# A convolution of VectorE moved in front of the copy of the attention values

## Chip, cores and metric

One NeuronCore of a Trainium2 chip runs the whole kernel. The metric is the device time of one execution in microseconds. Engines are called by their short names: PE (matrix engine), DVE (vector), ACT (scalar), POOL (GpSimd), SP (the queue that issues most transfers).

## What is computed

One layer of a hybrid streaming encoder on 1152 tokens (1024 of a prompt, 8 x 16 of samples), model width 1024, all in float32:

```python
h, gb, gc, q, k, v, g_conv, g_attn = split(rms_norm(x) @ w_in)
u  = gc * h
y_c = gb * causal_conv3(u)            # y = w0*u[t-2] + w1*u[t-1] + w2*u[t]
y_a = sliding_window_attention(rms_norm(q), rms_norm(k), v, sinks)
x  = x + (sigmoid(g_conv) * y_c + sigmoid(g_attn) * y_a) @ w_out
x  = x + (silu(rms_norm(x) @ w_gate) * (rms_norm(x) @ w_up)) @ w_down
```

The outputs are y for prompt and samples, the last keys and values, and the last two rows of u (the new state of the convolution). Window 128 rounded to chunks of 64, 16 heads of 64, 4 key heads.

## The kernel before

Every float32 product is made from three matmuls (high and low parts of weights and of activations, PASSES). The span has four stages: values, queries and keys (to about 189 us), the attention stage (189 to 523 us), late columns of the input projection with the output projection, and the feed-forward part to the end.

The change lies in the attention stage. It is a loop of 2 x 8 x 3 = 48 **slots**; slot z = 24i + 3t + u handles head group i, block t of 128 tokens, and part u (u = 0 and 1: four heads each of the prompt; u = 2: the samples). The last values of a slot are finished one slot later. Beside the attention PE computes 18 feature **tiles** of 128 columns of w_in (TILES; n = 0 to 17), each in three **groups of tokens** g = 0, 1, 2 of 384 columns. A tile's kind says what it is: 0 is h, 1 is gc, 2 is gb, 3 and 4 are gates. Each slot does one (n, g) unit, eight k-steps of three matmuls: units_of(z) gives n and g by end_slot, which is 3n + g.

PE's order in slot z: s1 (scores of z, L2126), four k-steps of the tile, s2 (eight transposes of the probabilities of z-1, L2174; waits p_ready of ACT), four k-steps, s3 (probabilities times values of z-1, L2192 or, behind a slot of samples, L2197; waits pt_ready of DVE). `feature_group` is L2201 to L2213.

DVE's order in slot z (L1563 to L1587):

- softmax_bias: the maxima of the scores (L1442), two small operations on them (L1444, L1447). ACT's exponentials (L1037, L1040) wait for them.
- out_transposed (L1430): the values copy, which brings the transposed probabilities of z-1 from PSUM to SBUF for s3; 128 x 1024 elements, or 128 x 256 behind a slot of samples. Where u = 2, after_s0 (L1422) follows.
- denominator (L1454, L1457), for which ACT's scaling (L1044) waits; it gives p_ready.
- conv (L1470 to L1493) where the unit of slot z-1 was of kind 1: three steps over the group's columns, step 0 a tensor_scalar (L1485), steps 1 and 2 a scalar_tensor_tensor (L1487), each but the first behind a wait for the step before it (conv_step). In the third group (g = 2) every step is two instructions, 256 columns of the prompt and 128 of samples, and two small copies of the tail (L1491, L1492) follow. Kind 1 are tiles 1, 5, 11 and 15, so that conv stands in slots 4, 5, 6; 16, 17, 18; 34, 35, 36; 46, 47; and once behind the loop (L1589).
- unit: the product of the tile of slot z with what is in branch (L1510, L1512 or L1519), which frees the PSUM bank.

POOL's order in this stage (L825 to L842): once in three slots it stages the queries and keys of the next block (L738, L742, L748, L754, L760, L769) and splits the next weight slab in four operations (L665); for i = 1 it adds parts of sums t1 (L809) in between, and in the last block all eight of t2 (L820, L822) one behind another.

Behind the loop DVE makes the last values copy, the last conv, and three sums (L1540, L1545) before unit(16, 0) (L1519).

Of the kernel before, what the change touches and what calls it, by code (L numbers as in the profile page):

```python
# [62 lines left out]
TILES = [(0, jj, kind) for jj in range(2) for kind in range(4)] + [(0, jj, 4) for jj in range(2)] + \  # L63
# [6 lines left out]

STEPS = 8
SLOTS = 3 * STEPS
PER_SLOT = 8
MIDDLE = 4


def end_slot(n, g):

    return (24 * n + 8 * g + 7) // PER_SLOT


def units_of(z):

    return [(n, g) for n in range(len(TILES)) for g in range(3) if end_slot(n, g) == z and z < 2 * SLOTS]


def slab_after(z):

    return [n + 2 for n in range(len(TILES) - 2) if end_slot(n, 2) + 1 == z and z <= 2 * SLOTS]


INSIDE = 2 * SLOTS * PER_SLOT // 24

PASSES = ((0, 0), (0, 1), (1, 0))

# [139 lines left out]
def build(nc, io):  # L235
    ctx = ExitStack()
    with ctx:
# [1112 lines left out]
        def _(dve):  # L1350
# [57 lines left out]
            for w in range(6):  # L1408
                a, g = divmod(w, 3)
                head_scale((g, w % 2), w, kT[:, a, P + g * G:P + (g + 1) * G], knw[:, :])  # L1410
            def query_scale(i, j, g):

                head_scale((g, (3 * j + g) % 2), 3 * (Q_FEAT + 4 * i + j) + g, O[:, 4 * i + j, g * G:(g + 1) * G])
# [4 lines left out]
            def after_s0(i, t):  # L1418

                q, par = STEPS * i + t, t % 2  # L1420
                dve.wait_ge(s0_done, q + 1)
                dve.tensor_scalar(ks[:, par, :], banks[:, 7, P:2 * P], qnw[:, :], None, ALU.mult).then_inc(s0_used, 1)  # L1422

            def out_transposed(i, t, u):

                z = SLOTS * i + 3 * t + u
                dve.wait_ge(s2_done, z + 1)
                n = 4 * P if u < 2 else P
                dst = PT[:, :, :, :].rearrange("p k h q -> p k (h q)")[:, :, 0:n]
                dve.tensor_copy(dst, banks[:, 5:7, 0:n]).then_inc(pt_ready, 1)  # L1430

            def softmax_bias(i, t, u):
                z, par = SLOTS * i + 3 * t + u, t % 2
                n = 4 if u < 2 else 1
                if u < 2:
                    sink = sinkb[:, bass.ds(8 * i, 8)].rearrange("p (s j) -> p s j", s=2)[:, :, 2 * u:2 * u + 2]
                    st = [soft[:, k, 0:4].rearrange("p (s j) -> p s j", s=2) for k in range(4)]
                else:
                    sink = sinkS[:, bass.ds(i, 1)]
                    st = [soft[:, k, 0:1] for k in range(4)]  # L1440
                dve.wait_ge(s1_done, z + 1)
                dve.tensor_reduce(soft[:, 0, 0:n], scores[:, 0:n, :], AX_X, ALU.max, negate=True).then_inc(soft_done, 1)  # L1442
                dve.wait_ge(soft_done, 5 * z + 1)
                dve.scalar_tensor_tensor(out=st[2], in0=sink, scalar=-1.0, in1=st[0], op0=ALU.mult, op1=ALU.min)\  # L1444
                    .then_inc(soft_done, 1)
                dve.wait_ge(soft_done, 5 * z + 2)
                dve.tensor_tensor(st[3], st[2], sink, ALU.add).then_inc(soft_done, 1)  # L1447
# [11 lines left out]
            def u_parts(g):  # L1459

                lo, hi = g * G, min((g + 1) * G, SEQ)
                return lo, hi

            def sample_view(buf, off):
                return buf[:, UP0:UW].rearrange("p (b c) -> p b c", b=DEC_B)[:, :, off:off + DEC_T]

            def sample_cols(a):
                return a[:, SEQ:TOK].rearrange("p (b c) -> p b c", b=DEC_B)

            def conv(i, jj, g):  # L1470

                lo, hi = u_parts(g)
                base = 18 * i + 3 * (3 * jj + g)
                n = TILES.index((i, jj, 1))
                dve.wait_ge(bank_free[LAST_BANKS[g] if n == len(TILES) - 1 else g], PAIR_FEAT + n + 1)
                for k in range(3):
                    w = cwT[:, k, bass.ds(2 * i + jj, 1)]
                    if k:
                        dve.wait_ge(conv_step, base + k)
                    parts = [(A[:, jj, lo:hi], U[:, lo + k:hi + k])]  # L1480
                    if g == 2:
                        parts.append((sample_cols(A[:, jj, :]), sample_view(U, k)))
                    for y, src in parts:
                        if k == 0:
                            ins = dve.tensor_scalar(y, src, w, None, ALU.mult)  # L1485
                        else:
                            ins = dve.scalar_tensor_tensor(out=y, in0=src, scalar=w, in1=y, op0=ALU.mult, op1=ALU.add)  # L1487
                    ins.then_inc(conv_step, 1)
                if g == 2:
                    j = bass.ds(2 * i + jj, 1)  # L1490
                    dve.tensor_copy(tails[:, j, 0:2].rearrange("p a r -> p (a r)"), U[:, UP0 - 2:UP0])  # L1491
                    dve.tensor_copy(tails[:, j, 2:].rearrange("p a (b r) -> p (a b) r", r=2),  # L1492
                                    sample_view(U, 2)[:, :, DEC_T - 2:DEC_T]).then_inc(tail_step, 1)  # L1493
# [69 lines left out]
            for i in range(2):  # L1563
                for t in range(STEPS):
                    for u in range(3):
                        z = SLOTS * i + 3 * t + u
                        softmax_bias(i, t, u)
                        if z == 0:
                            dve.wait_ge(kt_ready, 1)
                            dve.tensor_copy(kout[:, :, :].rearrange("p t c -> p (t c)"), banks[:, 5, :]).then_inc(kout_done, 1)  # L1570
                            after_s0(0, 0)
                        else:
                            bi, bz = divmod(z - 1, SLOTS)
                            out_transposed(bi, *divmod(bz, 3))
                        if u == 2 and (i, t) != (1, STEPS - 1):
                            after_s0(*divmod(STEPS * i + t + 1, STEPS))
                        denominator(i, t, u)
                        if z == 0:
                            query_scale(1, 3, 2)
                        for n, g in units_of(z - 1):  # L1580
                            if TILES[n][2] == 1:
                                conv(*TILES[n][0:2], g)
                            if TILES[n][2] >= 3:
                                unit(n, g)
                        for n, g in units_of(z):
                            if TILES[n][2] < 3:
                                unit(n, g)  # L1587
# [382 lines left out]
            for p in range(2):  # L1970
                last = NCH - 1
# [43 lines left out]
        def _(pe):  # L2015
# [199 lines left out]
            groups = [(n, g, kt) for n in range(len(TILES)) for g in range(NG) for kt in range(KT)]  # L2215
            for i in range(2):
                for t in range(STEPS):
                    for u in range(3):
                        z = SLOTS * i + 3 * t + u
                        bi, bz = divmod(z - 1, SLOTS)  # L2220
                        before = (bi, bz // 3, bz % 3)
                        s1(i, t, u)
                        following = divmod(STEPS * i + t + 1, STEPS)
                        for k, group in enumerate(groups[z * PER_SLOT:(z + 1) * PER_SLOT]):
                            if z == 0 and k == 1:
                                head_sums(1, 3 * PAIR_FEAT - 1)
                            if k == MIDDLE:
                                if z == 1:
                                    pe.wait_ge(kout_done, 1)
                                    pe.wait_ge(h_sd, 3 * PAIR_FEAT)  # L2230
                                if z:
                                    s2(*before)
                                else:
                                    s0(0, 0)
                                if u == 2 and following[0] < 2:
                                    s0(*following)
                            feature_group(*group)
                        if z:
                            used = STEPS * i + t + 2 if u == 2 and following[0] < 2 else 1 if z == 1 else None
                            s3(*before, used)  # L2240
            for k, group in enumerate(groups[2 * SLOTS * PER_SLOT:]):
                if k == 0:
                    s2(1, STEPS - 1, 2)
                if k == 4:
                    s3(1, STEPS - 1, 2)
                feature_group(*group)
# [265 lines left out]
```

## Time and profile before

| | |
|---|---|
| runs shown | 1660.37, 1660.65, 1661.24 us (median 1660.65) |
| the profiled execution | 1661.15 us, of which the span from first to last instruction is 1659.3 us |
| PE busy | 1641.2 us, 99% |
| DVE, POOL, ACT busy | 1041.4, 972.5, 726.4 us (63, 59, 44%) |
| granted clock of PE, mean | 1.000 |

All rows come from the one profiled execution. Times are microseconds from the start of the span. A row of the timeline gives start, duration, engine, line, operation, what it writes and reads, its form, how many like instructions are merged, and in brackets the idle time before it with what ended it. Matmuls overlap, and their ends are modelled, so that starts of PE say more than durations.

### The profile page before, as it was taken

Reading aid. Unit: us, or ns where it says so; the run is one execution under the profiler, and the core shown is the slowest. Engines: PE = TensorE matmul, PEld = TensorE weight load, DVE = VectorE, ACT = ScalarE, POOL = GpSimd, SP = SyncE. Lnnn points to the kernel's source line nnn. Section 1 sums busy time; section 2 is a strip of 40 time slices with the busy share of each in tenths; the row PEclk is TensorE's granted clock in tenths of the full one; section 3 lists DMA queues with packets and bytes.
Section 4 is the critical chain, followed back from the end, with each engine's and each line's share of the span. In section 5 each row is a group of like instructions: output and inputs, shape, how many; then the busy total and the mean of one; then the engine's idle time right before and its main releaser. Section 6 shows DMA issues by size and latency. Waiting matters only on the chain.

```text
span 1659.3 us, 28301 instructions
## 1 busy us (share of the span) xinstructions
PE 1641.2 (99%) x10775; PEld 1535.3 (93%) x10775; DVE 1041.4 (63%) x1602; ACT 726.4 (44%) x1635; POOL 972.5 (59%) x873
## 2 busy tenths in 40 slices
PE   7999999999999999999999999999999999999999
PEld 7999889998899999999889899999989999999998
DVE  6466664655659664475676767667687555555555
ACT  6333566666664313223155544544444433333331
POOL 3544533445554544443359978878878666666662
PEclk9999999999999999999999999999999999999999
DMA  5211111111110111114121333333233222222222
GB/s 180 49 39 38 48 33 33 33 33 33 41 38 13 52 52 52 52 45 159 53 90 51 105 113 95 98 113 102 91 130 104 84 77 89 77 80 86 87 79 76
DMA packets 124834, 120.44 MB, mean 73 GB/s; under 512 B 24218, under 2 KB 106430, under 8 KB 124704
## 3 DMA queue, kind: packets, MB, share of 16 engines
q1 hardware_dynamic: 119136, 115.89, 22.3%
q10 hardware_dynamic: 4896, 2.36, 0.5%
q8 instruction: 84, 1.38, 0.3%
q0 software_dynamic: 672, 0.43, 0.1%
q14 instruction: 46, 0.38, 0.1%
HBM read 113.34 MB, written 5.32 MB: 72 GB/s over the span
## 4 chain that ended last, share of the span: by engine, by line
PE 64%; DVE 2%; POOL 1%; issue 0%; ACT 0%; DVEq 0%; ACTq 0%
PE banks L2381 29%; PE banks L2442 15%; PE banks L2269 14%; PE banks L2319 5%; PE banks L2209 1%; PE banks L2464 1%; POOL ring_a L863 1%; PE banks L2358 0%; DVE act L1613 0%; DVE w_sums L1804 0%; DVE O L1659 0%; POOL ring_o L863 0%; DVE gate L1939 0%; DVE xc_full L1826 0%; POOL w_lo L658 0%
## 5 line engine op out<-in xcount | busy, mean ns | idle before, releaser
L2381 PE MATMUL banks<-xc_hi,ring_a 128*128 128x256 f32 (+1 forms) x1200 | 248.2, 296 | 0.6 <-POOL ring_a L863 0.6
L863 POOL TENSOR_TENSOR ring_a<-raw_f,ring_a 128x512 fp32r<-128x512 f32 x133 | 191.2, 1450 | 19.4 <-ACT ring_a L1232 18.4
L2381 PEld LDWEIGHTS banks<-xc_hi,ring_a 128*128 128x128 f32 x1200 | 196.6, 190 | 1.4 <-issue 1.0
L2381 PE MATMUL banks<-xc_lo,ring_a 128*128 128x256 f32 (+1 forms) x600 | 177.7, 296 | 0.0
L2209 PE MATMUL banks<-x_hi,w_hi 128*128 128x384 f32 x432 | 154.0, 356 | 0.3 <-DVE branch L1519 0.3
L1964 DVE TENSOR_TENSOR X<-banks,X 128x512 f32<-128x512 f32 x190 | 123.2, 683 | 36.4 <-PE banks L2442 36.2
L2209 PE MATMUL banks<-x_hi,w_lo 128*128 128x384 f32 x432 | 145.2, 336 | 0.0
L2209 PE MATMUL banks<-x_lo,w_hi 128*128 128x384 f32 x432 | 145.1, 336 | 0.0
L2269 PE MATMUL banks<-x_hi,late_ring 128*128 128x288 f32 x704 | 143.6, 295 | 0.0
L665 POOL TENSOR_TENSOR w_lo<-w_raw,w_hi 128x256 fp32r<-128x256 f32 x72 | 52.1, 756 | 147.2 <-ACT w_hi L916 147.2
L2381 PE MATMUL banks<-xc_hi,ring_o 128*128 128x256 f32 (+1 forms) x640 | 134.7, 296 | 0.0
L2442 PE MATMUL banks<-ring_a,h_act 128*128 128x512 f32 x570 | 133.3, 391 | 1.0 <-DVE X L1964 0.6
L2442 PEld LDWEIGHTS banks<-ring_a,h_act 128*128 128x128 f32 x570 | 105.9, 188 | 24.7 <-DVE X L1964 2.3
L863 POOL TENSOR_TENSOR ring_a<-w_sums,ring_a 128x512 fp32r<-128x512 f32 x60 | 85.2, 1420 | 73.8 <-ACT ring_a L1232 73.8
L2381 PEld LDWEIGHTS banks<-xc_lo,ring_a 128*128 128x128 f32 x600 | 113.8, 190 | 0.4
L2269 PEld LDWEIGHTS banks<-x_hi,late_ring 128*128 128x128 f32 x704 | 113.9, 188 | 0.0
L1232 ACT ACTIVATE ring_a<-raw_f 128x512 fp32r<-128x512 f32 x133 | 81.3, 624 | 73.3 <-PE banks L2442 54.3
L2269 PE MATMUL banks<-t_hi,late_ring 128*128 128x288 f32 x528 | 108.5, 295 | 0.0
L1393 DVE RECIPROCAL branch<-branch 128x384 f32<-128x384 f32 x30 | 76.6, 2552 | 48.5 <-ACT branch L986 48.5
L2381 PEld LDWEIGHTS banks<-xc_hi,ring_o 128*128 128x128 f32 x640 | 105.7, 190 | 0.2
L2269 PE MATMUL banks<-x_lo,late_ring 128*128 128x288 f32 x352 | 103.6, 294 | 0.0
L848 POOL TENSOR_TENSOR late_ring<-late_raw,late_ring 128x512 fp32r<-128x512 f32 x44 | 66.9, 1526 | 60.5 <-ACT late_ring L1107 60.5
(330 smaller groups left out, 4610.2 us busy)
## 6 DMA issues: line engine op xcount, KB each, us to landing
raw_f<-in_w_gate SPq DMA_DIRECT2D x88, 256.0 KB, 3.0
raw_f<-in_w_up SPq DMA_DIRECT2D x88, 256.0 KB, 3.1
raw_f<-in_w_down SPq DMA_DIRECT2D x88, 256.0 KB, 2.8
w_raw<-in_w_in SPq DMA_DIRECT2D x60, 256.0 KB, 3.4
late_raw<-in_w_in SPq DMA_DIRECT2D x44, 256.0 KB, 3.0
X<-in_x_prompt SPq DMA_DIRECT2D x16, 512.0 KB, 7.3
w_raw<-in_w_out SPq DMA_DIRECT2D x16, 256.0 KB, 3.0
out_y_prompt<-X SPq DMA_DIRECT2D x16, 256.0 KB, 2.0
```

The source lines that it names most:

```text
L665: ins = gp.tensor_tensor(ws[slab.split][1][:, part], raw[slab.slot][:, part], ws[slab.split][0][:, part].bitcast(F32), ALU.subtract)
L848: gp.tensor_tensor(late_view(n, 1), late_source(prod), late_view(n, 0).bitcast(F32), ALU.subtract)\
L863: gp.tensor_tensor(slot_view(n, 1), slot_source(n), slot_view(n, 0).bitcast(F32), ALU.subtract).then_inc(f_lo, 1)
L1232: act.activation(slot_view(n, 0), slot_source(n), ACT.Copy).then_inc(f_hi, 1)
L1393: dve.reciprocal(kr[:, bank[0], :], kr[:, bank[0], :]).then_inc(h_rs, 1)
L1964: dve.tensor_tensor(x, banks[:, row_bank(n), :], x, ALU.add).then_inc(y_free, 1)
L2209: mm = pe.matmul(banks[:, bank, 0:G], ws[n % 2][w][:, kt * P:(kt + 1) * P], xs[x][:, kt, g * G:(g + 1) * G], start=(kt == 0 and z == 0), s ...
L2269: mm = pe.matmul(banks[:, 2 * BANK_OF_PROD[prod] + u, 0:LN], late_view(n, w)[:, k, :], late_x(prod, x, u, k), start=(starts and k == 0 and ...
L2319: mm = pe.matmul(banks[:, bank, :], acts[act_slot][:, k, x, t * P:(t + 1) * P], split[w][:, k * 512:(k + 1) * 512], start=(k == 0 and n == ...
L2381: mm = pe.matmul(banks[:, bank, 0:nb], ring(n)[:, w, k * P:(k + 1) * P], xc[x][:, X_OF_PROD[j], k, 0:nb], start=(start and k == 0 and z == 0),
L2442: mm = pe.matmul(banks[:, row_bank(n), :], rows, ring(SLOT0[r] + 2 * hf + k)[:, w, :], start=(k == 0 and o == 0), stop=(k == 1 and o == 2))
L2464: mm = pe.matmul(banks[:, row_bank(n), :], rows, ring(SLOT0[r] + 2 * hf + k)[:, w, :], start=(c == NCH - 2 and k == 0 and o == 0), stop=(c ...
```

## The change

The convolution's call moves on DVE from behind the denominator to between softmax_bias and out_transposed; of a third group (g = 2) the first two of the three steps move, and the third step and the tail copies stay. The constants PER_SLOT and MIDDLE become tables with one entry for each u, with the same values.

```diff
@@ -70,13 +70,15 @@
 
 STEPS = 8
 SLOTS = 3 * STEPS
-PER_SLOT = 8
-MIDDLE = 4
+GROUPS = (8, 8, 8)
+AHEAD = (4, 4, 4)
+FIRST_GROUP = [sum(GROUPS) * (z // 3) + sum(GROUPS[:z % 3]) for z in range(2 * SLOTS + 1)]
 
 
 def end_slot(n, g):
 
-    return (24 * n + 8 * g + 7) // PER_SLOT
+    last = 24 * n + 8 * g + 7
+    return sum(last >= first for first in FIRST_GROUP) - 1
 
 
 def units_of(z):
@@ -89,7 +91,6 @@
     return [n + 2 for n in range(len(TILES) - 2) if end_slot(n, 2) + 1 == z and z <= 2 * SLOTS]
 
 
-INSIDE = 2 * SLOTS * PER_SLOT // 24
 
 PASSES = ((0, 0), (0, 1), (1, 0))
 
@@ -1467,13 +1468,13 @@
             def sample_cols(a):
                 return a[:, SEQ:TOK].rearrange("p (b c) -> p b c", b=DEC_B)
 
-            def conv(i, jj, g):
+            def conv(i, jj, g, steps=range(3)):
 
                 lo, hi = u_parts(g)
                 base = 18 * i + 3 * (3 * jj + g)
                 n = TILES.index((i, jj, 1))
                 dve.wait_ge(bank_free[LAST_BANKS[g] if n == len(TILES) - 1 else g], PAIR_FEAT + n + 1)
-                for k in range(3):
+                for k in steps:
                     w = cwT[:, k, bass.ds(2 * i + jj, 1)]
                     if k:
                         dve.wait_ge(conv_step, base + k)
@@ -1486,7 +1487,7 @@
                         else:
                             ins = dve.scalar_tensor_tensor(out=y, in0=src, scalar=w, in1=y, op0=ALU.mult, op1=ALU.add)
                     ins.then_inc(conv_step, 1)
-                if g == 2:
+                if g == 2 and 2 in steps:
                     j = bass.ds(2 * i + jj, 1)
                     dve.tensor_copy(tails[:, j, 0:2].rearrange("p a r -> p (a r)"), U[:, UP0 - 2:UP0])
                     dve.tensor_copy(tails[:, j, 2:].rearrange("p a (b r) -> p (a b) r", r=2),
@@ -1570,6 +1571,9 @@
                             dve.tensor_copy(kout[:, :, :].rearrange("p t c -> p (t c)"), banks[:, 5, :]).then_inc(kout_done, 1)
                             after_s0(0, 0)
                         else:
+                            for n, g in units_of(z - 1):
+                                if TILES[n][2] == 1:
+                                    conv(*TILES[n][0:2], g, range(3) if g < 2 else range(2))
                             bi, bz = divmod(z - 1, SLOTS)
                             out_transposed(bi, *divmod(bz, 3))
                         if u == 2 and (i, t) != (1, STEPS - 1):
@@ -1578,8 +1582,8 @@
                         if z == 0:
                             query_scale(1, 3, 2)
                         for n, g in units_of(z - 1):
-                            if TILES[n][2] == 1:
-                                conv(*TILES[n][0:2], g)
+                            if TILES[n][2] == 1 and g == 2:
+                                conv(*TILES[n][0:2], g, (2,))
                             if TILES[n][2] >= 3:
                                 unit(n, g)
                         for n, g in units_of(z):
@@ -2221,10 +2225,10 @@
                         before = (bi, bz // 3, bz % 3)
                         s1(i, t, u)
                         following = divmod(STEPS * i + t + 1, STEPS)
-                        for k, group in enumerate(groups[z * PER_SLOT:(z + 1) * PER_SLOT]):
+                        for k, group in enumerate(groups[FIRST_GROUP[z]:FIRST_GROUP[z + 1]]):
                             if z == 0 and k == 1:
                                 head_sums(1, 3 * PAIR_FEAT - 1)
-                            if k == MIDDLE:
+                            if k == AHEAD[u]:
                                 if z == 1:
                                     pe.wait_ge(kout_done, 1)
                                     pe.wait_ge(h_sd, 3 * PAIR_FEAT)
@@ -2238,7 +2242,7 @@
                         if z:
                             used = STEPS * i + t + 2 if u == 2 and following[0] < 2 else 1 if z == 1 else None
                             s3(*before, used)
-            for k, group in enumerate(groups[2 * SLOTS * PER_SLOT:]):
+            for k, group in enumerate(groups[FIRST_GROUP[2 * SLOTS]:]):
                 if k == 0:
                     s2(1, STEPS - 1, 2)
                 if k == 4:
```

## Rows read from the trace of the kernel before

**Rows 1.** The page, part 1: busy us, share of the span, instructions.

```profile
PE 1641.2 (99%) x10775; PEld 1535.3 (93%) x10775; DVE 1041.4 (63%) x1602; ACT 726.4 (44%) x1635; POOL 972.5 (59%) x873
```

**Rows 2.** The waits of PE: who waited for whom, us, times, longest.

```profile
PE banks L2041 <- DVE xn_p L1370: 7.9, 1, 7.9
...
PE banks L2192 <- issue: 1.4, 2, 0.8
```

**Rows 3.** Timeline of slot 4, with the copy of slot 5: DVE, PE, POOL.

```profile
216.34 0.16 DVE L1447 TENSOR_TENSOR soft<-soft,sinkb 128x4 f32<-128x4 f32 x1
...
218.02 1.23 DVE L1430 COPY probsT<-banks 128x1024 f32<-128x1024 f32 x1 [1.51 <-PE banks L2174]
...
219.44 0.39 DVE L1485 TENSOR_SCALAR branch<-u,cwT 128x384 f32<-128x384 f32 x1
...
219.87 1.27 DVE L1487 SCALAR_TENSOR_TENSOR branch<-u,cwT,branch 128x384 f32<-128x384 f32 x2
...
224.77 1.23 DVE L1430 COPY probsT<-banks 128x1024 f32<-128x1024 f32 x1 [2.18 <-PE banks L2174]
...
220.00 1.08 PE L2192 MATMUL banks<-probsT,v_stage 128*64 128x256 f32 x8
...
216.44 0.73 POOL L754 TENSOR_TENSOR k_lo<-k_full,k_hi 128x256 fp32r<-128x256 f32 x1
217.13 1.43 POOL L760 TENSOR_TENSOR q_lo<-O,q_hi 128x256 fp32r<-128x256 f32 x2
```

**Rows 4.** Timeline of slot 6: DVE, PE, POOL.

```profile
230.37 0.67 DVE L1447 TENSOR_TENSOR soft<-soft,sinkb 128x4 f32<-128x4 f32 x1
231.41 0.43 DVE L1430 COPY probsT<-banks 128x256 f32<-128x256 f32 x1 [0.37 <-PE banks L2174]
...
232.72 0.73 DVE L1485 TENSOR_SCALAR branch<-u,cwT 128x256 f32<-128x256 f32 x2
233.49 1.80 DVE L1487 SCALAR_TENSOR_TENSOR branch<-u,cwT,branch 128x256 f32<-128x256 f32 x4
...
233.32 0.27 PE L2197 MATMUL banks<-probsT,cache_v_rows 128*128 128x128 f32 x1
...
230.28 2.83 POOL L665 TENSOR_TENSOR w_lo<-w_raw,w_hi 128x256 fp32r<-128x256 f32 x4 [11.38 <-ACT w_hi L916]
```

**Rows 5.** Timeline of slot 46: DVE, PE, POOL.

```profile
498.22 1.35 DVE L1447 TENSOR_TENSOR soft<-soft,sinkb 128x4 f32<-128x4 f32 x1
...
500.90 1.62 DVE L1485 TENSOR_SCALAR branch<-u,cwT 128x384 f32<-128x384 f32 x1
...
502.55 1.67 DVE L1487 SCALAR_TENSOR_TENSOR branch<-u,cwT,branch 128x384 f32<-128x384 f32 x1
...
504.26 1.65 DVE L1487 SCALAR_TENSOR_TENSOR branch<-u,cwT,branch 128x384 f32<-128x384 f32 x1
...
500.94 1.08 PE L2192 MATMUL banks<-probsT,v_stage 128*64 128x256 f32 x8
...
499.51 1.42 POOL L822 TENSOR_TENSOR t_full<-t_full,x_lo 128x576 f32<-128x576 f32 x1
...
500.89 1.41 POOL L822 TENSOR_TENSOR t_full<-t_full,x_lo 128x576 f32<-128x576 f32 x1
...
502.26 1.55 POOL L822 TENSOR_TENSOR t_full<-t_full,x_lo 128x576 f32<-128x576 f32 x1
...
503.77 1.73 POOL L822 TENSOR_TENSOR t_full<-t_full,x_lo 128x576 f32<-128x576 f32 x1
```

**Rows 6.** Timeline of slot 47 and of tile 17's first group: DVE, PE.

```profile
507.01 1.22 DVE L1430 COPY probsT<-banks 128x1024 f32<-128x1024 f32 x1
...
508.33 1.08 PE L2192 MATMUL banks<-probsT,v_stage 128*64 128x256 f32 x8 [0.57 <-issue]
...
523.04 0.41 PE L2209 MATMUL banks<-x_hi,w_hi 128*128 128x384 f32 x1 [0.30 <-DVE branch L1519]
```

**Rows 7.** Busy us of the first 10 us: PE, PEld, DVE, ACT, POOL; PEclk, DMA share, GB/s.

```profile
0.00:10.00 10.00, 1.94 (x8) 1.57 (x8) 1.63 (x3) 4.57 (x8) 2.23 (x16) 1.00 0.80 268
```

## The prediction

> **What bounds the kernel now.** I read the page first: PE is busy 99% of the span and every other engine 63% or less [rows 1], so a change on DVE can only act through what PE waits for. PE's own list of waits comes next [rows 2]: the attention stage, about 189 to 523 us, has two waits of L2192 (1.4 us together; one of them is the 0.57 us of slot 47 [rows 6]) and 0.30 us of L2209 [rows 6]. The chain of waits does not reach back into this stage, so the stage is read slot by slot in the timelines, for PE's instruction s3 (L2192, L2197), which needs the values copy of DVE (L1430, through pt_ready) at a fixed place in PE's order. Every slot is then one question: how long before s3 does the copy end? In slot 4 it ends at 218.02 + 1.23 = 219.25 and s3 starts at 220.00 [rows 3]; PE pays only for what goes beyond that slack.
>
> **The change, part by part.** The tables GROUPS, AHEAD and FIRST_GROUP give 8 groups a slot and a middle at 4, as the two constants did: PE, POOL and ACT issue the same instructions in the same order. I cost that at nothing. On DVE no instruction is added or removed: of the 12 convolutions 11 move from behind the denominator to between the maxima (L1442 to L1447) and the copy L1430; the twelfth stands behind the loop and stays. Four of them are first groups (slots 4, 16, 34, 46), four second groups (5, 17, 35, 47), three third groups (6, 18, 36), of which the third step and the tail copies stay behind the denominator. No DMA moves. What is queued behind the convolution now: the copy (PE's s3 waits for it), the denominator (ACT's L1044 waits, then PE's transposes L2174 half a slot later), then the unit of the next tile.
>
> The stretch that the convolution leaves is worth what PE waits there for a late DVE: the 0.57 us in slot 47 and 0.30 us at 523.04 [rows 6], no more. The stretch that it enters decides.
>
> **Who has the port.** A step takes 0.39 us (L1485) or 0.62 us (L1487 in pairs of 1.27) for 384 columns when POOL is quiet [rows 3], but 1.62, 1.67 and 1.65 us in slot 46 [rows 5], where POOL runs 576-column operations. The ends tell the rule: POOL's operations end at 502.30, 503.81 and 505.50, the three steps at 502.52, 504.22 and 505.91. A step that finds a POOL operation under way ends 0.22 (L1485) or 0.41 us (L1487) after that operation's end. And POOL's next operation gets in each time between two steps, so each step pays for one operation. A POOL operation held by a step grows from 1.41 to 1.55 and 1.73 us. The tiny L1447 is caught in the same way: 0.16 us free [rows 3], 0.67 in slot 6 [rows 4], 1.35 in slot 46 [rows 5]. The copy L1430 reads PSUM and is not caught: 1.22 us beside POOL in slots 4 and 47.
>
> **Second groups** (slots 5, 17, 35, 47): DVE idled 2.18 us before the copy at 224.77 [rows 3], and a free convolution takes 0.39 + 1.27 = 1.66 us. POOL has nothing to do there after its L760 of the slot before. Nothing; at the end in slot 47, where POOL's eight long operations are over, the same.
>
> **First groups in slots 4, 16, 34.** POOL starts L754 at 216.44, 0.10 us behind L1447, and the two L760 follow to 218.56 [rows 3]. With POOL first, L1485 ends at 216.44 + 0.73 + 0.22 = 217.39; the first L760 (0.14 longer, as the operation of 1.55 us against 1.41, so to 218.00) lets the next step end at 218.41; the second L760, held until then (0.32 longer, as the one of 1.73), ends at about 219.0 and the last step at 219.42. The copy starts 0.08 earlier, as DVE's unwaited successors do, takes 1.22 and ends at 220.56; s3 starts 0.10 behind a copy that it waits for (507.01 + 1.22 = 508.23 against 508.33, [rows 6]), at 220.66 where it stood at 220.00: 0.66 us. With DVE first at 216.44 the same count gives about 0.2. I take 0.66, since POOL got in first at every step [rows 5]. Three times: **+2.0** (bounds 0 and 2.1).
>
> **Third groups in slots 6, 18, 36.** POOL splits a weight slab in four operations from 230.28 to 233.11 [rows 4]; L1447 ends with the first at 231.04. Two steps are four instructions (256 and 128 columns each): caught behind the operations ending at about 231.72, 232.46 and 233.18 they end at 231.87, 232.55 and 233.46, and the fourth, free, at 233.73. The small copy takes 0.43: 233.65 to 234.07, where it now ends at 231.84; s3 (L2197) follows at 234.17 instead of 233.32: 0.85 us. Without the port it would be (0.73 + 1.80/2) = 1.6 us at most behind 231.04, a copy ending at 233.1, and nothing. I take 0.85, three times: **+2.5** (bounds 0 and 3).
>
> **First group in slot 46.** Here POOL runs eight 576-column operations without a gap. L1447 ends at 499.57, and L822 starts at 499.51 [rows 5]. L1485 waits for it: 499.51 + 1.42 + 0.22 = 501.15. The second L822 (1.41 + 0.14) ends at 502.44, the step at 502.85; the third, held as the one of 1.73 us, at 504.13, the step at 504.54. The copy, which now stands right behind L1447, runs from 504.46 to 505.68, and s3 starts at 505.78 instead of 500.94: **+4.8**. If DVE wins the first turn, one operation less is waited for, about +3.5.
>
> **What slot 47 and the end of the stage give back.** Today DVE comes out of slot 46 late: its copy of slot 47 starts at 507.01 and s3 idles 0.57 us; at 523.04 PE waits 0.30 us for L1519, the end of a DVE queue without a gap [rows 6]. In the new order all that this queue waits for comes from PE and is as late as PE itself, and the convolution no longer stands in front of slot 47, so both waits go: **-0.9** (bounds -0.9 and 0). From 523 us on the chain of waits runs over PE, so a shift stays to the end.
>
> Sum: 2.0 + 2.5 + 4.8 - 0.9 = +8.4 us. The profiled execution took 1661.15 us (span 1659.3), 0.5 above the median of 1660.65; against it the sum is 1669.55, and for the median I say **1669.0**. Changes below 0.2% (3.3 us) a measurement of this kernel can hardly tell from none.
>
> **Rivals.** *1. The port is free or kept (not slower).* If DVE holds the port over its successive steps and POOL waits, slot 46 costs 1.66 us of steps from 499.57, a copy ending at about 502.35 and s3 at 502.45 instead of 500.94: +1.5, less 0.9, and nothing elsewhere: +0.6, 1661.3. If it does not meet POOL at all, only the -0.9 is left: 1659.8. The point that decides is whether POOL's next operation comes in between two steps; the idle DVE time before the copies (1.51 and 2.18 us [rows 3]) speaks for this rival, all three steps of slot 46 [rows 5] against it. 0.08.
> *2. One operation a convolution.* Each convolution waits once, then runs through. Slot 46: steps end at 501.15, 501.81, 502.47, copy 503.61, s3 503.71: +2.8 - 0.9; slots 4, 16, 34 nothing, slots 6, 18, 36 about 0.05 each: +2.0, 1662.7. Against it: the steps of slot 46, with the same semaphores between them as here, waited each [rows 5]. 0.09.
> *3. The clock falls.* PE would stand idle 4.8 us in slot 46. In this trace it did nothing for 7.9 us and then ran at a granted 1.00 [rows 2, 7], so the sum takes the 2.4 GHz level throughout. If the clock fell to 1.2 GHz for one slot (500.94 to 508.33 without the idle 0.57: 6.8 us [rows 5, 6]), that slot would take up to 6.8 us more: up to 1675.8. 0.05.
> The Trainium skill ("TensorE: Matmul & The Clock Gate", What's actually happening) says that an idle array drops to 1.2 GHz and must be busy again to return. By that rule the time would be this rival's; the first 10 us of the trace don't bear it out.
> *4. DVE's queue behind slot 47 stays late:* the 0.9 is not given back, and one more step is caught there (1.65): 2.5 more, 1671.5. For it, the split of a slab (L665) that runs somewhere beside that queue. 0.06.
>
> **How the numbers follow.** The forecast has 0.72. Its own range, with DVE first here and there and the unseen port turns, is +4.5 to +9 us, 1665 to 1669.7. To hold 8 in 10 I reach down over rival 2 in part and up a little into rival 4: 1663 to 1671. Faster by over 0.2% needs 3.3 us of PE waits to go, and PE's list of waits holds 1.7 for s3 and L1519 [rows 2, 6]: 0.01. Within 0.2%: rivals 1 and 2 less a little, 0.16. Slower: 0.83.
>
> **What would show it.** Right: in slot 46 (near 500 us, later by the shifts before) L1485 and two L1487 of 1.4 to 1.7 us each ahead of L1430, and an idle time of 4 to 5 us before L2192, by far PE's longest in the stage; L2197 of slots 6, 18, 36 about 0.85 us late and L2192 of slots 4, 16, 34 up to 0.7 late; second groups at 0.39 and 0.62; no wait of L2209 for L1519 at the end. Wrong: steps of 0.4 and 0.6 us in slot 46, a PE gap below 3 us there, or a stage no longer than now.

## The result, and the profile after

The changed kernel took **1670.6 us** (median of 4 runs, 1669.99 to 1671.44) against 1660.51 us (1660.16 to 1661.24) of the kernel before on the same chip: a ratio of 1.0060, with a 95% interval from 1.0048 to 1.0072. That is 10.1 us slower; the forecast was 1669.0, in a range from 1663 to 1671.

In this text a DVE instruction is "caught" when it has to wait for an operation of POOL, and "the port" is the name for what the two engines can't have at the same time. The runs show the waiting, not the circuit behind it.

The lines of the changed kernel stand one further down on DVE, POOL and ACT (L1430 is L1431, L1485 is L1486) and four on PE (L2192 is L2196, L2197 is L2201). First the waits of PE, as in [rows 2] (who waited for whom: us, times, longest):

```profile
PE banks L2045 <- DVE xn_p L1371: 7.8, 1, 7.8
PE banks L2196 <- issue: 7.2, 5, 4.7
PE banks L2201 <- issue: 1.9, 3, 0.7
```

The 1.4 us of s3's waits have become 7.2 and 1.9, and they are in the slots of the forecast beside the one of before in slot 1: slots 1, 4, 16, 34 and 46, and slots 6, 18, 36. The entry of L2209 behind L1519 is gone.

Slot 4, the timeline of DVE, POOL and PE, which answers to [rows 3]:

```profile
215.42 0.16 DVE L1448 TENSOR_TENSOR soft<-soft,sinkb 128x4 f32<-128x4 f32 x1
215.50 0.96 DVE L1486 TENSOR_SCALAR branch<-u,cwT 128x384 f32<-128x384 f32 x1
216.50 1.98 DVE L1488 SCALAR_TENSOR_TENSOR branch<-u,cwT,branch 128x384 f32<-128x384 f32 x2
218.39 1.21 DVE L1431 COPY probsT<-banks 128x1024 f32<-128x1024 f32 x1
...
215.51 0.73 POOL L755 TENSOR_TENSOR k_lo<-k_full,k_hi 128x256 fp32r<-128x256 f32 x1
216.20 1.85 POOL L761 TENSOR_TENSOR q_lo<-O,q_hi 128x256 fp32r<-128x256 f32 x2
...
219.71 0.44 PE L2196 MATMUL banks<-probsT,v_stage 128*64 128x256 f32 x2 [0.57 <-issue]
```

L1486 took 0.96 us instead of 0.39, and ended at 216.46, 0.22 us behind POOL's L755 (216.24). By the profile's times it had started 0.01 us before it and lost the port all the same. The two L1488 took 1.98 instead of 1.27, the copy ended at 219.60 and s3 started 0.11 later.

Slot 6, which answers to [rows 4]:

```profile
230.69 1.58 DVE L1486 TENSOR_SCALAR branch<-u,cwT 128x256 f32<-128x256 f32 x2
232.31 1.13 DVE L1488 SCALAR_TENSOR_TENSOR branch<-u,cwT,branch 128x256 f32<-128x256 f32 x2
233.36 0.41 DVE L1431 COPY probsT<-banks 128x256 f32<-128x256 f32 x1
...
230.01 2.89 POOL L666 TENSOR_TENSOR w_lo<-w_raw,w_hi 128x256 fp32r<-128x256 f32 x4 [11.28 <-ACT w_hi L917]
...
233.88 0.35 PE L2201 MATMUL banks<-probsT,cache_v_rows 128*128 128x128 f32 x1 [0.65 <-issue]
```

Slot 46, which answers to [rows 5], and s3 of slot 47, with its last tile matmul ahead of it, to [rows 6]:

```profile
503.14 1.66 DVE L1486 TENSOR_SCALAR branch<-u,cwT 128x384 f32<-128x384 f32 x1
504.83 3.30 DVE L1488 SCALAR_TENSOR_TENSOR branch<-u,cwT,branch 128x384 f32<-128x384 f32 x2
508.05 1.21 DVE L1431 COPY probsT<-banks 128x1024 f32<-128x1024 f32 x1
...
509.36 0.44 PE L2196 MATMUL banks<-probsT,v_stage 128*64 128x256 f32 x2 [4.67 <-issue]
...
517.38 0.34 PE L2213 MATMUL banks<-x_hi,w_lo 128*128 128x384 f32 x1
517.65 0.44 PE L2196 MATMUL banks<-probsT,v_stage 128*64 128x256 f32 x2
```

The three steps ran at 1.66 and twice 1.65 us, and PE stood idle for 4.67 us. In slot 47 s3 waits no more (0.27 us behind the last tile matmul, as in a quiet slot), and yet from s3 to s3 it is 517.65 - 509.36 = 8.29 us, where the kernel before took 7.39 with its wait of 0.57. The stretches behind the gap show why (length, busy us of PE, PEld, DVE, ACT, POOL, granted clock, DMA share, GB/s):

```profile
509.00:510.00 1.00, 0.64 (x6) 0.57 (x8) 0.97 (x4) 0.42 (x2) 0.39 (x1) 0.98 0.00 0
510.00:513.00 3.00, 3.00 (x14) 2.27 (x10) 0.91 (x5) 2.58 (x9) 0.00 (x0) 0.50 0.00 0
513.00:514.00 1.00, 1.00 (x6) 1.00 (x6) 0.93 (x3) 0.33 (x3) 0.00 (x0) 0.81 0.00 0
514.00:516.00 2.00, 2.00 (x17) 1.97 (x15) 0.80 (x2) 0.00 (x0) 0.00 (x0) 1.00 0.00 0
```

PE's granted clock fell to 0.50, which is 1.2 GHz, and came back between 513 and 514 us.

How late each s3 is against the kernel before, worked out from the starts in the two timelines (the difference in a slot, less the difference in the slot in front, so that the two executions' different beginnings drop out):

| slots | changed kernel, us each | forecast |
|---|---|---|
| 4, 16, 34 | +0.64 | +0.66 |
| 5, 17, 35 | +0.01 or 0.02 | 0 |
| 6, 18, 36 | +0.79 to +0.82 | +0.85 |
| 7, 19, 37 | +0.07 or 0.08 | 0 |
| 46 | +4.74 | +4.8 |
| 47 | +0.90 | -0.57 |
| all other slots | 0.00 or 0.01 | 0 |

The slots add up to 3 x 0.64 + 0.04 + 2.41 + 0.23 + 4.74 + 0.90 = 10.2; the wait at the end of the stage that is gone takes 0.3 off: 9.9, beside 10.1 in the medians. (The two profiled spans differ by 8.9 us only, since the first s3 of the changed kernel's execution came 0.9 us earlier. In the profiled executions of the experiments it comes from 0.8 us earlier to 0.7 us later than in the kernel before, so that where there is a single time it is a rough check, and the shifts of s3 are what counts.)

### The profile page after: what moved, and what is told of

It reads as the page before. It is cut to its first block, busy times and chain, and to the rows that moved or that the text cites. A ratio compares the mean times of both kernels' runs of the same rounds, so it can differ in the third digit from the quotient of the medians.

```text
span 1668.2 us, 28304 instructions
## 1 busy us (share of the span) xinstructions
PE 1642.9 (98%) x10775; PEld 1535.9 (92%) x10775; DVE 1044.2 (63%) x1602; ACT 726.4 (44%) x1635; POOL 975.3 (58%) x873
## 3 DMA queue, kind: packets, MB, share of 16 engines
q8 instruction: 84, 1.38, 0.3%
## 4 chain that ended last, share of the span: by engine, by line
PE 94%; DVE 2%; POOL 1%; issue 1%; ACT 1%; DMA 0%; SPq 0%; DVEq 0%; ACTq 0%
PE banks L2385 28%; PE banks L2273 14%; PE banks L2446 14%; PE banks L2213 14%; PE banks L2032 7%; PE banks L2323 5%; PE banks L2196 2%; PE banks L2178 2%; PE banks L2055 2%; PE banks L2158 1%; PE banks L2068 1%; PE banks L2468 1%; POOL ring_a L864 1%; PE banks L2167 1%; PE banks L2201 0%
## 5 line engine op out<-in xcount | busy, mean ns | idle before, releaser
L864 POOL TENSOR_TENSOR ring_o<-raw_f,ring_o 128x512 fp32r<-128x512 f32 x66 | 96.6, 1472 | 8.5 <-ACT ring_o L1233 8.1
```

Of the source, the lines that this page charges most:

```text
L864: gp.tensor_tensor(slot_view(n, 1), slot_source(n), slot_view(n, 0).bitcast(F32), ALU.subtract).then_inc(f_lo, 1)
```

## The experiments

Kernels that move some of the convolutions have a function in place of the change's two conditions; each experiment gives its own rule:

```diff
+def ahead_steps(z, g):
+    return ...
...
                             for n, g in units_of(z - 1):
-                                if TILES[n][2] == 1:
-                                    conv(*TILES[n][0:2], g, range(3) if g < 2 else range(2))
+                                if TILES[n][2] == 1 and ahead_steps(z, g):
+                                    conv(*TILES[n][0:2], g, range(ahead_steps(z, g)))
...
-                            if TILES[n][2] == 1 and g == 2:
-                                conv(*TILES[n][0:2], g, (2,))
+                            if TILES[n][2] == 1 and ahead_steps(z, g) < 3:
+                                conv(*TILES[n][0:2], g, range(ahead_steps(z, g), 3))
```

In these kernels s3 is L2201 (behind a slot of samples L2206), the copy L1436 and the steps L1491 and L1493; in the gated one a line further on.

### 1. Only slot 46

```diff
+    return 3 if z == 46 else 0
```

> Only the convolution of slot 46 stands ahead of the copy, the ten others are where they were before. Port theory (a step that finds a POOL operation under way ends with it, and POOL's next gets in between two steps) with the fall of the clock seen in the changed kernel: slots up to 45 as before to 0.1 us; three steps of 1.6 to 1.7 us ahead of L1431; s3 of slot 46 later by 4.7 us; then PE's granted clock at 0.5 for some 3 us, so that slot 47 takes 8.3 us from s3 to s3 (7.4 before); the 0.3 us wait on the third group's unit at the end gone: +5.2 us, 1665.7. Rival (the steps cost only their free 1.66 us in front of the copy): +1.5 at most in slot 46, no fall of the clock, +0.6 us.

Measured: 1666.57 us (ratio 1.0036, 1.0023 to 1.0049), 6.0 us above 1660.61. All slots up to 45 are as before; s3 of slot 46 is 4.74 us late; the clock fell, and slot 47 adds 0.74. With the wait at the end gone, the slots give 4.74 + 0.74 - 0.3 = 5.2 us, as expected.

```profile
505.96 0.70 PE L2201 MATMUL banks<-probsT,v_stage 128*64 128x256 f32 x2 [4.67 <-issue]
...
505.50:508.90 3.40, 2.94 (x14) 1.89 (x14) 1.06 (x4) 2.60 (x8) 0.48 (x1) 0.50 0.00 0
```

The port theory's numbers came to 0.04 us in slot 46; the rival's 1.5 us is out. More than half of the changed kernel's loss is this one convolution.

### 2. All but slot 46

```diff
+    return 0 if z == 46 else 3 if g < 2 else 2
```

> All moved but the convolution of slot 46, which stays behind the denominator. Port theory: slots 4, 16, 34 cost 0.64 each, slots 6, 18, 36 0.8 and 0.08 behind each, +4.5 up to slot 45 as in the changed kernel; slot 46 nothing; but DVE comes out of slot 46 late as before (three caught steps of 1.6 us), so that the convolution of slot 47, now ahead of the late copy, adds its free 1.66 us to PE's wait in slot 47 (0.57 before, 2.2 now); the wait at the end goes: +5.7 us, 1666.2. Rival (the parts add up, so this is the changed kernel without slot 46's share): +4.6 us, PE's wait in slot 47 stays 0.57. No fall of the clock by either.

Measured: 1667.77 us (ratio 1.0041, 1.0027 to 1.0056), 7.2 us slower, more than slot 46 alone and more than either theory said. Slots up to 45 add the same 4.6 us as in the changed kernel, slot 46 nothing. Slot 47 then is late by 1.59 us, as the port theory had it:

```profile
506.66 3.35 DVE L1493 SCALAR_TENSOR_TENSOR branch<-u,cwT,branch 128x384 f32<-128x384 f32 x2
...
510.41 0.41 DVE L1448 TENSOR_REDUCE soft<-banks 128x1 f32<-128x256 f32 x1
...
511.12 0.41 DVE L1491 TENSOR_SCALAR branch<-u,cwT 128x384 f32<-128x384 f32 x1
511.57 1.27 DVE L1493 SCALAR_TENSOR_TENSOR branch<-u,cwT,branch 128x384 f32<-128x384 f32 x2
512.76 1.22 DVE L1436 COPY probsT<-banks 128x1024 f32<-128x1024 f32 x1
...
514.08 0.69 PE L2201 MATMUL banks<-probsT,v_stage 128*64 128x256 f32 x2 [2.17 <-issue]
...
513.90:517.20 3.30, 3.12 (x13) 2.08 (x14) 1.33 (x7) 1.59 (x5) 0.00 (x0) 0.50 0.00 0
```

The caught steps of slot 46 keep DVE to 510, then the free convolution of slot 47 stands in front of the late copy. The parts don't add up: with the clock left out, moving slot 46's convolution costs 4.74 us in its own slot and takes 2.2 off the next (+1.59 here; -0.64 in experiment 6, where two of its steps are moved). What no theory had is the last row: the clock fell here too, behind an idle time of 2.17 us, and slot 48 (the s3 behind the loop) took 1.46 us more. It did not fall in every execution: four of the five have a mean granted clock of 0.999 and took 1667.63 to 1667.99 us, the fifth has 1.000 and took 1666.34.

### 3. The second groups alone

```diff
+    return 3 if g == 1 else 0
```

> Only the second groups (slots 5, 17, 35, 47) stand ahead of the copy. Port theory: nothing in slots 5, 17 and 35 (0.02 us), since no POOL operation runs there; in slot 47 the convolution stands in front of a copy that is late already, since the caught convolution of slot 46 is still behind its denominator: s3 of slot 47 1.6 us later, PE idle 2.2 us before it, and the wait for the unit at the end gone: +1.2 us if the clock stays at 1.00, +1.9 to +2.7 if it falls as in the run without slot 46. Rival (second groups are free everywhere, as the forecast had it): 0.

Measured: one time, 1663.84 us beside 1661.03. Slots 5 and 17 add 0.00 us, slot 47 adds 1.60 with an idle time of 2.17 us, and the clock fell (1.55 us in slot 48). Slot 35 adds 0.31, which neither theory had:

```profile
421.04 2.30 DVE L1493 SCALAR_TENSOR_TENSOR branch<-u,cwT,branch 128x384 f32<-128x384 f32 x2
...
427.70 1.08 PE L2201 MATMUL banks<-probsT,v_stage 128*64 128x256 f32 x8 [0.24 <-DVE cache_kT L1428]
```

In slot 34 the first group's convolution, here behind the denominator, is caught (2.30 us for two steps that take 1.27 free), since POOL has work of t1 beside it. DVE comes late to slot 35, its free convolution makes the copy start 0.8 us later against the tile matmuls than in slot 5, and s3 waits for the small operation behind the copy. So a second group is free where POOL is quiet and DVE is in time, and only there.

### 4. The first groups of slots 4, 16 and 34 alone

```diff
+    return 3 if z in (4, 16, 34) else 0
```

> Only the first groups of slots 4, 16 and 34 stand ahead. Port theory: L1486 and the first L1488 are caught by L755 and the two L761 of POOL (128x256, 0.73 us each free), the copy ends 1.3 us later, s3 later by 0.64 us in each of the three slots, nothing elsewhere: +1.9 us. Rival (the 0.64 comes from what the second and third groups do together with them): 0.1 us or less a slot.

Measured: 0.64, 0.64 and 0.65 us in the three slots, at most 0.03 in those behind, nothing elsewhere, 1.97 in all; one time, 1663.46 us.

### 5. The third groups alone

```diff
+    return 2 if z in (6, 18, 36) else 0
```

> Only the two steps of the third groups in slots 6, 18 and 36 stand ahead. Port theory: of the four instructions three are caught by POOL's split of a weight slab (L666), s3 later by 0.8 us in each of the three slots and 0.08 us in the slot behind, because DVE reaches its maxima late: +2.6 us. Rival (the free time of the four instructions, 1.6 us, is what makes the small copy late): at most 0.1 us a slot, as the copy would end at 233.1 and s3 starts at 233.32.

Measured: 0.82 us in each of the three slots and 0.07 to 0.08 in each behind, 2.7 in all; one time, 1662.98 us. Experiments 4 and 5 show that the two costs don't hang on each other. That both are of the port is worked out, not tested by taking POOL away: the steps' free time would have cost nothing or 0.1, and the caught steps end behind POOL's operations as in slot 46.

### 6. Two of slot 46's three steps

```diff
+    return 2 if z == 46 else 0
```

> Only slot 46 is changed, and of its convolution only two of the three steps stand ahead of the copy, the third behind the denominator. Port theory (each step waits for one more POOL operation): the copy is 1.65 us earlier than with three steps, s3 of slot 46 is 3.1 us late (4.74 with three), PE idle about 3.1 us before it. Rival (a convolution pays one fixed wait, then runs): 4.74 less the free 0.62 us of a step, 4.1. Of the clock: the run without slot 46 fell to 0.5 after an idle time of 2.2 us, so it falls here too, +0.7 to 1.6 in the slot behind.

Measured: s3 of slot 46 is late by 3.11 us, 1.63 less than with three steps. A step costs one POOL operation, not its own 0.62 us; the convolution with one fixed wait (4.1) is out. But the clock, which I had expected to fall, stayed at 1.00, and slot 47 gave its 0.64 us back: one time, 1663.56 us beside 1660.08.

### 7. The same kernel once more

> The kernel with two of slot 46's three steps ahead once more. PE is idle 3.0 us before s3 of slot 46 in every execution. If the length of an idle time decides whether the clock falls, it stays at 1.00 as in the first profile and the time is 1663.6; if it depends on when the idle time comes, it may fall this time, and the slot behind is 0.7 us or more longer.

Measured: one time, 1664.84 us beside 1660.76. PE was idle for 3.00 us where it had been 3.04, and this time the clock fell. First profile, then the second, s3 of slot 46, the stretch behind it and s3 of slot 47:

```profile
504.46 0.44 PE L2201 MATMUL banks<-probsT,v_stage 128*64 128x256 f32 x2 [3.04 <-issue]
...
505.50:508.90 3.40, 3.40 (x26) 3.37 (x25) 1.88 (x5) 2.51 (x10) 0.34 (x1) 1.00 0.00 0
...
511.20 0.44 PE L2201 MATMUL banks<-probsT,v_stage 128*64 128x256 f32 x2
```

```profile
504.12 0.44 PE L2201 MATMUL banks<-probsT,v_stage 128*64 128x256 f32 x2 [3.00 <-issue]
...
505.50:508.90 3.40, 3.40 (x14) 3.40 (x13) 1.54 (x5) 2.17 (x9) 0.01 (x1) 0.50 0.00 0
...
512.40 0.44 PE L2201 MATMUL banks<-probsT,v_stage 128*64 128x256 f32 x2
```

From s3 to s3 it is 6.74 us at full clock and 8.28 at the fall: **1.54 us is what the fall costs here**, in one and the same program. In 3.4 us 26 matmuls run at the one level and 14 at the other. Whether it comes is not settled by the length of the idle time alone.

### 8. POOL kept away from slot 46

Only the convolution of slot 46 ahead, and POOL begins its eight operations of t2 only when the copy of slot 46 is done:

```diff
                     gp.wait_ge(v_staged, 2 * STEPS)
+                    gp.wait_ge(pt_ready, 46)
```

> Only the convolution of slot 46 stands ahead of the copy, and POOL begins its eight operations of t2 only when that copy is done (one wait more on POOL), so that nothing of POOL runs beside the three steps. Port theory: the steps take 0.4, 0.62 and 0.62 us, the copy starts as soon as PE's transposes are done, s3 of slot 46 is not late (0.1 us at most) and the clock stays at 1.00 there. The cost turns up behind it: the eight operations now run beside slot 47 and its convolution, where each step is caught, and PE waits for the unit of the last group some 2 to 5 us. Rival (the place in DVE's order is what costs, whatever POOL does): s3 of slot 46 late by 4.7 us as before.

```profile
497.24 0.16 DVE L1454 TENSOR_TENSOR soft<-soft,sinkb 128x4 f32<-128x4 f32 x1
497.32 0.42 DVE L1492 TENSOR_SCALAR branch<-u,cwT 128x384 f32<-128x384 f32 x1
497.78 1.27 DVE L1494 SCALAR_TENSOR_TENSOR branch<-u,cwT,branch 128x384 f32<-128x384 f32 x2
498.96 1.22 DVE L1437 COPY probsT<-banks 128x1024 f32<-128x1024 f32 x1
...
500.41 1.42 POOL L827 TENSOR_TENSOR t_full<-x_hi,t_full 128x576 f32<-128x576 f32 x1 [6.43 <-DVE probsT L1437]
...
500.92 0.44 PE L2202 MATMUL banks<-probsT,v_stage 128*64 128x256 f32 x2
```

DVE's order is that of experiment 1, and s3 of slot 46 is late by 0.00 us instead of 4.74. So it is POOL's operations that make this position dear. The cost moved, if not where I had put it: slot 47's own convolution, caught, makes the copy of slot 48 late (PE idle 2.07 us there, and the clock stayed at 1.00), and the wait for the last unit was gone. One time, 1662.9 us beside 1660.08.

### 9 and 10. A gap of PE by itself

The kernel before, with the copy of slot 22 made n times more ahead of the one that counts (n = 4, then 2):

```diff
+                for k in range(n if z == 21 else 0):
+                    dve.tensor_copy(dst, banks[:, 5:7, 0:n]).then_inc(again, 1)
+                    dve.wait_ge(again, k + 1)
                 dve.tensor_copy(dst, banks[:, 5:7, 0:n]).then_inc(pt_ready, 1)
```

(n in the range is the 4 or 2; in the view it is the width.)

> The kernel before, with the values copy of slot 22 (a quiet one: no convolution, no POOL operation beside it) made four times more, 1.26 us each, ahead of the one that counts. Measures what a gap of PE costs by itself: s3 of slot 22 late by 4 x 1.26 - 0.65 = 4.4 us. If the fall of the clock comes from the idle time alone, the granted clock is 0.5 behind it for some 3 us and the next two slots are 0.7 to 1.6 us longer: +5.1 to +6.0 us. If it hangs on something of slot 46 (POOL's operations beside it), the clock stays at 1.00: +4.4 us.

> The same with two copies more: s3 of slot 22 late by 2 x 1.26 - 0.65 = 1.9 us. The run without slot 46 fell to 0.5 after 2.2 us of idle time, so the clock may fall here: then +2.6 to +3.5 us, else +1.9 us.

With four copies s3 was 4.38 us late, and the clock was at 0.50 for 6.8 us; slot 23 was 2.60 us longer: one time, 1667.49 us beside 1660.08. With two it was 1.86 late, and the clock stayed; one time, 1663.65 us, where the first s3 already came 0.7 us later. First s3 of slot 22 and the stretch behind it with four copies, then s3 with two:

```profile
344.00 0.70 PE L2196 MATMUL banks<-probsT,v_stage 128*64 128x256 f32 x2 [4.31 <-issue]
...
342.90:349.70 6.80, 5.70 (x22) 4.66 (x23) 2.44 (x7) 3.71 (x12) 0.00 (x0) 0.50 0.00 0
```

```profile
342.82 0.44 PE L2196 MATMUL banks<-probsT,v_stage 128*64 128x256 f32 x2 [1.79 <-issue]
```

POOL does nothing in this gap (its last operation ends at 338.18, s3 starts at 344.00): the fall comes with PE's idle time, and needs nothing of slot 46.

### 11. The convolution of slot 46 put off by a slot

From the kernel before:

```diff
+                        if z == 47:
+                            conv(1, 1, 0)
                         for n, g in units_of(z - 1):
-                            if TILES[n][2] == 1:
+                            if TILES[n][2] == 1 and z != 46:
                                 conv(*TILES[n][0:2], g)
```

> The kernel before, with only the convolution of slot 46 moved, and moved the other way: from behind slot 46's denominator to behind slot 47's, in front of slot 47's own convolution, where POOL's eight long operations are over. Port theory: the three steps take 0.4, 0.62 and 0.62 us instead of 1.62, 1.67 and 1.65; DVE reaches the maxima of slot 47 in time, the wait of 0.57 us before its s3 goes (s3 to s3 0.64 us shorter), and so does the 0.3 us wait for the unit of the last group, as 3.3 us of DVE's time are saved: -1.1 us, 1659.4, little beside the spread of the runs. Rival (DVE's queue at the end is as full as before, since the convolution is only put off): slot 47 gains 0.64, the wait for the unit grows by as much: no difference.

```profile
500.73 4.19 POOL L822 TENSOR_TENSOR t_full<-t_full,x_lo 128x576 f32<-128x576 f32 x3
...
503.02 1.92 DVE L1444 SCALAR_TENSOR_TENSOR soft<-sinkS,soft 128x1 f32<-128x1 f32 x1
504.97 0.16 DVE L1447 TENSOR_TENSOR soft<-soft,sinkS 128x1 f32<-128x1 f32 x1
505.54 1.22 DVE L1430 COPY probsT<-banks 128x1024 f32<-128x1024 f32 x1 [0.41 <-PE banks L2176]
...
523.09 0.41 PE L2211 MATMUL banks<-x_hi,w_hi 128*128 128x384 f32 x1 [0.72 <-DVE branch L1519]
```

Measured: 1661.08 us beside 1661.03 (ratio 1.0001, 0.9992 to 1.0010): no difference. The steps ran free and slot 47 gained its 0.64 us, but a later s3 behind the loop (0.33; it stands as slot 48 in these counts) and a longer one for L1519 (0.72 for 0.30) took it back. The rival was right: this gain was on loan.

### 12. And the last unit ahead of the low part of t2

Experiment 11, and behind the loop:

```diff
+            unit(16, 0)
             t_low(1, t2_lo[:, :, :], t2_f[:, :, :], t2_hi[:, :, :])
-            unit(16, 0)
```

> As the run with the convolution of slot 46 put off by a slot, and behind the loop the unit (16, 0), for which PE waited 0.7 us there, stands ahead of the low part of t2 (2.55 us) instead of behind it. The unit ends 2.5 us earlier, PE's wait for it goes, and nothing on PE needs the low part of t2 before 536 us. If that wait was what took back the 0.64 us of slot 47: -0.2 +0.64 and the 0.3 us of the kernel before, -0.9 to -1.1 us against it, 1660.0 beside 1661.0; PE waits for nothing between slot 2 and the late columns but 0.2 us in slot 48. If another wait stands behind it: no difference.

```profile
527.29 0.44 PE L2211 MATMUL banks<-x_hi,w_hi 128*128 128x384 f32 x1 [0.81 <-DVE branch L1519]
```

Measured: 1661.04 beside 1660.76 (ratio 1.0001, 0.9992 to 1.0010). The wait for the first group's unit went and came back 4 us later as 0.81 us for the second group's, which the low part of t2 now delays. No version here beats the kernel before.

## Why the prediction was right, and what it lacked

**The slack and the port: right, with their sizes.** The rule that a step ends 0.22 or 0.41 us behind the POOL operation that it finds, and that POOL gets in between any two steps, gave 0.66, 0.85 and 4.8 us; 0.64, 0.8 and 4.74 came. Experiments 1, 4 and 5 show each cost alone, 6 that it is one operation a step, and 8 that in slot 46 it is nothing without POOL. The rule is not without exception: L1444 in experiment 11 began while one POOL operation ran (to 503.54) and ended only with the next (504.92). No moved step did that. Rivals 1 and 2 (free or kept port, one wait a convolution) are out by these. Rival 4 is out as well: s3 of slot 47 waits no more, and the wait for L1519 is gone.

**First turns.** I took POOL as the winner of the close starts, with 0.2 us for slots 4, 16, 34 and 3.5 for slot 46 if DVE won. POOL won them all: in slot 4 DVE's step started 0.01 us ahead of POOL's and still ended 0.22 behind it.

**Third groups** had an after-effect that I had at nothing: 0.08 us in slots 7, 19 and 37.

**Second groups at nothing** was right for the changed kernel, but only because slot 46's own convolution had left the stretch in front of slot 47. Experiments 2 and 3 show +1.6 us there otherwise, and experiment 3 shows +0.31 in slot 35 when slot 34's convolution stays where it was. "Nothing" was argued from POOL and DVE's idle time in slot 5 alone.

**What slot 47 gives back: the step that was mis-sized.** The forecast had -0.9 for the two waits. Both went, as it said. But slot 47 came out at +0.90 instead of -0.57, because the clock fell. That was rival 3: the sum put the clock at nothing, and I gave it 0.05, on the strength of the trace's first 10 us, where PE had stood idle for 7.9 us and then showed 1.00 [rows 7]. That was misread. The kernel before has the same eight transposes ten microseconds later:

```profile
7.92 1.94 PE L2041 MATMUL banks<-ident,xn_p 128*128 128x128 f32 x8 [7.92 <-DVE xn_p L1370]
...
18.17 1.03 PE L2041 MATMUL banks<-ident,xn_p 128*128 128x128 f32 x8
```

They took 1.94 us behind the idle time and 1.03 us later, and the matmuls of 256 columns in between start 0.21 us apart up to 17.1 us and 0.12 us apart from 17.3 us on. So PE ran at about half its later rate there, and the trace's clock record begins only at 17.3 us: the 1.00 in front of it is no measurement. Read this way, the first 10 us speak for rival 3 and not against it. The rival's price was mis-sized as well: it was a bound of 6.8 us for a slot at half the clock, and experiment 7 measures 1.54. The Trainium skill ("TensorE: Matmul & The Clock Gate", What's actually happening) has this fall, and the trace of the changed kernel agrees with it: 0.50 between 510 and 513 us, behind 4.67 us of idle time. Which gaps bring it the page does not settle for this kernel: it fell behind shorter ones too, and not behind each (see below).

Put together: 2.0 + 2.5 + 4.8 - 0.9 = 8.4 was forecast; 1.9 + 2.4 + 0.3 + 4.7 - 0.9 + 1.5 = 9.9 is what the slots show. The 1.5 of the clock are what carried the time from the likeliest value to the upper edge of the range. That it still lies inside is luck in part: the range went up to 1671 for rival 4 and not for the clock, and a longer stretch at 0.50, as in experiment 9, could have carried it out.

**Open:** what decides whether the clock falls. It fell behind idle times of 2.17 us (twice), 3.00, 4.31 and 4.67 (twice), and not behind 1.79, 2.07 and 3.04, nor in one of the five executions of experiment 2.

## What to carry to other kernels

Before a DVE operation that reads its tensors from SBUF (here tensor_scalar, tensor_tensor and scalar_tensor_tensor; the copy of the values from PSUM was never caught: 1.21 to 1.23 us for 128x1024 in every run) is moved into an idle stretch, look at what POOL does in that stretch: the price here was one POOL operation for each DVE instruction, once two, and not the free duration, so that many short instructions pay most. An order that fills DVE's idle time is worth nothing while PE waits for none of it; compute the slack of the instruction that PE waits for, slot by slot, and look for the one slot that differs. And when a change opens a gap on PE (here it took 2.17 us, and not every gap did it), give the clock behind it a term of its own, and look for its level in the matmuls' spacing as well as in the clock column.

## What the runs showed that was not expected

- PE's granted clock fell to 0.50 behind gaps of 2.17 to 4.67 us in the middle of the program, and in two executions of one kernel with the same 3.0 us gap it fell once and once not. The fall cost 1.54 us where it was measured alone, and 2.60 us in the slot behind the gap of 4.31 us, where the level stayed at 0.50 for twice as long.
- What a fall cost follows the time that PE worked at 0.50, and not the time that the level stood there. In experiments 1, 2, 7 and 9 PE worked 2.96, 3.19, 3.41 and 5.74 us at that level, and the cost was 1.38, 1.46, 1.54 and 2.60 us, 0.45 to 0.47 of it each time. In experiments 1, 2 and 9 the level had fallen before the gap ended, and that part cost nothing. (In experiment 1 the 1.38 is the +0.74 of slot 47 and the 0.64 that it would have given back.)
- The price of a busy port is set by POOL's operations far more than by the size of DVE's: L1444 on a 128x1 tile took 1.92 us in experiment 11, over the ends of two POOL operations, where it takes 0.16 free.
- Not every DVE instruction that reads SBUF is caught: in slot 46 of the kernel before, a reduction of eight columns (L1454, 0.15 us) and the reciprocal behind it (L1457, 0.18 us) ran beside a 576-column operation of POOL at the same durations as elsewhere.
